# One block for recurrence and FFN, FFN weights loaded ahead over the dead gate weights, output rows packed three blocks to a bank

**Profiler page.** The page is one execution under the profiler, slowest core; times in us unless marked ns, Lnnn a source line. Parts: engine busy times, 40 slices in busy tenths (PEclk is TensorE's granted clock), DMA queues, the critical chain, the costliest instruction groups (busy, mean ns, idle before and its releaser), DMA issues. The chain is left out here.

```text
span 781.7 us, 14152 instructions; the slowest of 8 cores (773.5 to 781.7 us)
## 1 busy us (share of the span) xinstructions
PE 731.8 (94%) x5836; PEld 664.4 (85%) x5836; DVE 396.0 (51%) x1073; ACT 259.3 (33%) x553; POOL 48.5 (6%) x66
## 2 busy tenths in 40 slices
PE   6799999999899999999999999999997799999990
PEld 3477885666699999999999999999997799999990
DVE  0466666455408049770689418891386344443001
ACT  4655436645512124232243222341231222222001
POOL 0244021201030000000000000000000100000000
PEclk9799999999979999999999999999998889999996
DMA  8976295866533317251274412544052989998902
GB/s 256 287 228 186 57 244 163 276 216 196 160 61 108 135 55 217 75 175 48 80 228 123 137 55 83 174 122 136 1 146 72 321 266 260 266 261 236 261 10 31
DMA packets 39200, 125.32 MB, mean 160 GB/s; under 512 B 4384, under 2 KB 9280, under 8 KB 39136
## 3 DMA queue, kind: packets, MB, share of 16 engines
q1 hardware_dynamic: 38720, 123.58, 53.6%
q0 software_dynamic: 416, 0.84, 0.6%
HBM read 122.22 MB, written 1.68 MB: 158 GB/s over the span
## 5 line engine op out<-in xcount | busy, mean ns | idle before, releaser
L1274 PE MATMUL ps<-h_own,w_raw 128*128 128x148 f32 x768 | 101.4, 290 | 0.6 <-DMA w_raw<-in_w_za 0.6
L1274 PEld LDWEIGHTS ps<-h_own,w_raw 128*128 128x128 f32 x768 | 97.9, 190 | 0.8 <-issue 0.8
L1733 PE MATMUL ps<-h,w_ffn 128*128 128x148 f32 x704 | 92.6, 295 | 3.9 <-DVE h L1802 3.4
L1733 PEld LDWEIGHTS ps<-h,w_ffn 128*128 128x128 f32 x704 | 91.7, 195 | 4.9 <-issue 3.6
L185 DVE TENSOR_TENSOR w_lo<-w_to_split,w_hi 128x1024 fp32r<-128x1024 f32 x29 | 35.0, 1219 | 107.7 <-ACT w_hi L176 107.7
L208 PE MATMUL ps<-h_hi,w_hi 128*128 128x352 f32 (+3 forms) x256 | 76.9, 300 | 1.7 <-PEq L255 1.7
L208 PE MATMUL ps<-w_hi,h_hi 128*128 128x256 f32 (+2 forms) x268 | 76.8, 286 | 0.0
L209 PE MATMUL ps<-w_lo,h_hi 128*128 128x256 f32 (+2 forms) x268 | 76.7, 286 | 0.0
L210 PE MATMUL ps<-w_hi,h_lo 128*128 128x256 f32 (+2 forms) x268 | 76.4, 285 | 0.0
L210 PE MATMUL ps<-h_hi,w_lo 128*128 128x352 f32 (+3 forms) x256 | 76.0, 297 | 0.0
L209 PE MATMUL ps<-h_lo,w_hi 128*128 128x352 f32 (+3 forms) x256 | 75.8, 296 | 0.0
(11 more groups left out here) (296 smaller groups left out, 1284.7 us busy)
## 6 DMA issues: line engine op xcount, KB each, us to landing
w_raw<-in_w_ada SPq DMA_DIRECT2D x48, 512.0 KB, 6.2
w_ffn<-in_w_up SPq DMA_DIRECT2D x44, 512.0 KB, 5.6
w_to_split<-in_w_gate SPq DMA_DIRECT2D x24, 512.0 KB, 5.4
w_ffn<-in_w_down SPq DMA_DIRECT2D x16, 512.0 KB, 5.4
x_then_keys_values<-in_x_t SPq DMA_DIRECT2D x8, 578.0 KB, 11.2
w_raw<-in_w_q SPq DMA_DIRECT2D x8, 512.0 KB, 6.1
w_raw<-in_w_rf SPq DMA_DIRECT2D x8, 512.0 KB, 5.1
w_raw<-in_w_rb SPq DMA_DIRECT2D x8, 512.0 KB, 6.0
```

Source lines behind the costliest of these rows:

```text
L1274: m = nc.tensor.matmul(PS[:, bank, i * NO:(i + 1) * NO], w[:, k, :], HO[:, k, :], start=k == 0, stop=k == KC - 1)
L1733: m = nc.tensor.matmul(up_bank(i), w[:, k, :], H2[:, k, :], start=k == 0, stop=k == KC - 1)
```

**Timings so far.**

- median of 3 runs: 780.41 us (779.48 to 783.25)
- the profiled execution: 783.52 us
- its span, slowest core (core 2): 781.7 us
- spans of the 8 cores: 773.5 to 781.7 us
- TensorE (PE) busy: 731.8 us, 94%
- VectorE (DVE) busy: 396.0 us, 51%
- ScalarE (ACT) busy: 259.3 us, 33%
- last merge ends: 603.89 us
- first up product starts: 623.84 us

**Reference program.**

```python
o_rec = rmsnorm(o_f + o_b[:, ::-1], r_gain) * jax.nn.silu(rg)      # per recurrent head
merged = jax.nn.sigmoid(za) * attn + jax.nn.sigmoid(zr) * rec      # 8 blocks of 128, one per head
x = x + g1 * (merged @ w_o)                                        # 1024 x 1024
h = rmsnorm(x, norm2) * (1.0 + sc2) + sh2
...
u = h @ w_up                                                       # 1024 x 5632
u = up[:, :-2] * conv_w[0] + up[:, 1:-1] * conv_w[1] + up[:, 2:] * conv_w[2] + conv_b
a, b = jnp.split(u, 2, axis=-1)
x = x + g2 * ((jax.nn.silu(a) * b) @ w_down)                       # 2816 x 1024
y = rmsnorm(x, final_norm)
```

**Change tried.** Recurrence and FFN return their five engine programs, and one block runs the first and then the second on each engine. The FFN's tiles are placed from the address where the tiles of the gate weights and of the split h begin (`mix_at`), up to where the recurrence's own begin; so SyncE can load `w_o` blocks 4 and 5 once the last gate unit is used, ahead of `zr` and `za` of the last head, and `w_o` 6 and 7 and the first 8 up units right behind `x_own`, during the last head. Output blocks 0 to 2 share PSUM bank 0, blocks 3 to 5 bank 1; 6 and 7 have banks 2 and 3. The products that don't need the last merge are done as 18 ahead of `outputs`, 2 behind it, 11 behind `squares`: 31 where 28 stood. ScalarE makes one small square root ahead of the last head's output. Squares of blocks 0 to 5 are summed on GpSimd, and TensorE multiplies that sum and blocks 6 and 7 by the ones. The recurrence no longer waits at its end for the states' stores.

```diff
-WO_AHEAD = 4
+WO_BANK = (0, 0, 0, 1, 1, 1, 2, 3)
+WO_AHEAD = (18, 20, 31)
...
+    _early = [("wo", j, "ffn") for j in (4, 5)] if _h == RH - 1 else []
+    UNITS += ... if _v else _own[:4] + _early + _g[:2] + _own[4:] + _g[2:]
+UNITS += [("wo", j, "raw") for j in range(4)] + [("wo", j, "ffn") for j in (6, 7)]
 END_C = len(UNITS)
-UNITS += [("wo", j, "raw" if j < WO_AHEAD else "ffn") for j in range(KC)] + [("up", j, "ffn") for j in range(2 * FB)]
+UNITS += [("up", j, "ffn") for j in range(2 * FB)]
...
             for h in range(RH):                                  # recurrence, SyncE
+                if h == RH - 1:
+                    st.load_to(sp, UNIT_AT["rg", h] + 1)
+                    sp.wait_ge(st.used["split"], NSPLIT)
                 st.load_to(sp, UNIT_AT["za", h] + 1)
...
-            st.load_to(sp, END_C + WO_AHEAD)
+            st.load_to(sp, UNIT_AT["wo", 3] + 1)
             st.wait_used(sp, "za", RH - 1)
             sp.dma_start(HO[:, :, :], a["x_own"]).then_inc(t["x_own_in"], 16)
             sp.dma_start(t["OM"][:, :], a["own_mask"]).then_inc(t["x_own_in"], 16)
+            st.load_to(sp, END_C + RINGS["ffn"] - 4)
             states_out(RH - 1)
-            sp.wait_ge(state_st, 16 * RH)
...
                 if h == RH:                                      # recurrence, TensorE
                     ...
-                    for j in range(WO_AHEAD):
-                        w, _ = st.raw_unit(pe, "wo", j)
-                        for k in range(KC - 1):
-                            nc.tensor.matmul(PS[:, j, 0:NO], w[:, k, :], ATT[:, k, :], start=k == 0, stop=False)
+                    t["output_rows"](0, WO_AHEAD[0])
...
                 if h:
                     outputs(h - 1)
+                if h == RH:
+                    t["output_rows"](WO_AHEAD[0], WO_AHEAD[1])
...
                 if h:
                     squares(h - 1)
+                if h == RH:
+                    t["output_rows"](WO_AHEAD[1], WO_AHEAD[2])
...
                 else:                                            # recurrence, ScalarE
                     own_keys(h - 1)
+                    nc.scalar.activation(EARLY[:, :], t["eps"][:, :], ACT.Sqrt)
                 if h:
                     take_out(h - 1)
...
+        for j in range(1, 6):                                    # FFN, GpSimd
+            pool.wait_ge(sq_ok, j + 1)
+            if j > 1:
+                pool.wait_ge(part_sum, j - 1)
+            nc.gpsimd.tensor_tensor(SQ[:, 0, :], SQ[:, 0, :], SQ[:, j, :], ALU.add).then_inc(sum_ok if j == 5 else part_sum, 1)
...
+    def output_rows(n0, n1):
+        for n in range(n0, n1):
+            j, k = divmod(n, KC - 1)
+            w, _ = st.raw_unit(nc.tensor, "wo", j)
+            bank, c = place(j)
+            nc.tensor.matmul(PS[:, bank, c:c + NO], w[:, k, :], ATT[:, k, :], start=k == 0 and c == 0, stop=False, skip_group_check=True)
...
-            for j in range(KC):                                  # FFN, TensorE
-                if j >= WO_AHEAD:
-                    pe.wait_ge(wo_ok, j - WO_AHEAD + 1)
+        def last_rows(j0, j1):
+            for j in range(j0, j1):
                 w, used = st.raw_unit(pe, "wo", j)
-                for k in range(KC - 1 if j < WO_AHEAD else 0, KC):
-                    m = nc.tensor.matmul(PS[:, j % WO_AHEAD, 0:NO], w[:, k, :], ATT[:, k, :], start=k == 0, stop=k == KC - 1)
+                bank, c = place(j)
+                m = nc.tensor.matmul(PS[:, bank, c:c + NO], w[:, KC - 1, :], ATT[:, KC - 1, :], start=False, stop=True, skip_group_check=True)
                 m.then_inc(used, 1)
-                if j:
-                    pe.wait_ge(sq_ok, j)
-                    nc.tensor.matmul(PS[:, B_SS, 0:NO], t["ones"][:, :], SQ[:, (j - 1) % 2, :], start=j == 1, stop=False).then_inc(ss_done, 1)
...
+        pe.wait_ge(t["merged_ok"], RH)
+        last_rows(0, 3)
+        ahead = WO_AHEAD[2]
+        for j in range(3, KC):
+            output_rows(max(ahead, 7 * j), 7 * j + 7)
+            last_rows(j, j + 1)
+        pe.wait_ge(sum_ok, 1)
+        nc.tensor.matmul(PS[:, B_SS, 0:NO], t["ones"][:, :], SQ[:, 0, :], start=True, stop=False)
+        for j in range(6, KC):
+            pe.wait_ge(sq_ok, j + 1)
+            m = nc.tensor.matmul(PS[:, B_SS, 0:NO], t["ones"][:, :], SQ[:, j, :], start=False, stop=j == KC - 1)
+        m.then_inc(ss_done, 1)
```

More of the change, by code:

```diff
@@ L114 @@
 UNIT_AT = {u[:2]: n for n, u in enumerate(UNITS)}
+NSPLIT = sum(u[2] == "split" for u in UNITS)
 RING_AT = [sum(v[2] == u[2] for v in UNITS[:n]) for n, u in enumerate(UNITS)]
@@ L237, in build @@
         t["OM"], t["x_own_in"] = sb("own_mask", [P, NO]), sem("x_own_in")
+        mix_at = -(-nc.sbuf_base // 32) * 32
         with ExitStack() as mixers:
@@ L279, in _ @@
                         second[4](dve)
+            rec_at = nc.sbuf_base
             with ExitStack() as s:
[L281 to L285, removed]
+                first = recurrent_phase(nc, a, o, t, st, allocator(s), sem)
+                second = ffn_phase(nc, a, o, t, st, mix_at, rec_at, sem)
+                with nc.Block() as block:
+                    @block.sync
+                    def _(sp):
+                        first[0](sp)
+                        second[0](sp)
+                    @block.gpsimd
+                    def _(pool):
+                        first[1](pool)
+                        second[1](pool)
+                    @block.scalar
+                    def _(act):
+                        first[2](act)
+                        second[2](act)
+                    @block.tensor
+                    def _(pe):
+                        first[3](pe)
+                        second[3](pe)
+                    @block.vector
+                    def _(dve):
+                        first[4](dve)
+                        second[4](dve)
 def key_chunks():
@@ L1667, in ffn_phase, with sync, states_in, states_out @@
-def ffn_phase(nc, a, o, t, st, sb, sem):
-    PS, vec, MOD, A2, ATT = t["PS"], t["vec"], t["MOD"], t["A2"], t["ATT"]
+    def sync(sp):
+        def states_in(h):
+            if h >= 2:
+                sp.wait_ge(sp_ok, h - 1)
+            sp.dma_start(S0[:, h % 2, :, :], a["state"][h]).then_inc(s0_in, 16)
+        def states_out(h):
+            sp.wait_ge(sf_ok, h + 1)
+            sp.dma_start(o["state"][h], SF[:, h % 2, :, :]).then_inc(state_st, 16)
+        sp.dma_start(CM[:, :], a["c_causal"]).then_inc(const_in, 16)
+        states_in(0)
+        states_in(1)
+        for h in range(RH):
+            if h == RH - 1:
+                st.load_to(sp, UNIT_AT["rg", h] + 1)
+                sp.wait_ge(st.used["split"], NSPLIT)
+            st.load_to(sp, UNIT_AT["za", h] + 1)
+            if h:
+                states_out(h - 1)
+            if 1 <= h < RH - 1:
+                states_in(h + 1)
+        st.load_to(sp, UNIT_AT["wo", 3] + 1)
+        st.wait_used(sp, "za", RH - 1)
+        sp.dma_start(HO[:, :, :], a["x_own"]).then_inc(t["x_own_in"], 16)
+        sp.dma_start(t["OM"][:, :], a["own_mask"]).then_inc(t["x_own_in"], 16)
+        st.load_to(sp, END_C + RINGS["ffn"] - 4)
+        states_out(RH - 1)
@@ new lines, in gpsimd @@
+    def gpsimd(pool):
+        pool.dma_start(MASK[:, :], a["pad_mask"]).then_inc(mask_in, 16)
+        pool.dma_start(HEADS[:, :], a["c_heads_at"]).then_inc(mask_in, 16)
+        nc.gpsimd.memset(KB[:, :], 1.0).then_inc(set_ok, 1)
+        for dst, src in ((t["XH"], HH), (t["XL"], HL)):
+            nc.gpsimd.memset(dst[:, :, 0, OA[1] - OA[0]:96].bitcast(F32), 0.0)
+            for s, r0, (c0, c1) in ((0, 0, OA), (0, 96, C2), (1, 0, (C0[0], C1[1])), (1, 96, OC)):
+                m = nc.gpsimd.tensor_copy(dst[:, :, s, r0:r0 + c1 - c0], src[:, :, c0:c1].bitcast(F32))
+        m.then_inc(tiles_ok, 1)
@@ new lines, in tensor, with gates, own, transposes @@
+    def tensor(pe):
+        def gates(h, i):
+            if h and i == 0:
+                pe.wait_ge(gate_out, 3 * h)
+                pe.wait_ge(v_out, NTILE * ((h - 1) // 2 + 1))
+            if i == 2:
+                pe.wait_ge(part_ok, h + 1)
+            wh, wl = st.parts("gate", 3 * h + i, P)
+            st.wait_split(pe, "gate", 3 * h + i)
+            mid = G0[0] + CUT
+            for b, c, (c0, c1) in (((B_G0, 0, (G0[0], mid)), (B_G, 0, (mid, C0[1]))), ((B_G, C0[1] - mid, (C1[0], G1[1])),), ((B_G0, CUT, (G2[0], C2[1])),))[i]:
+                for k in range(KC):
+                    m = three_pass(nc, PS[:, b, c:c + c1 - c0], wh[:, k, :], wl[:, k, :], HH[:, k, c0:c1], HL[:, k, c0:c1], k == 0, k == KC - 1)
+            m.then_inc(st.used["split"], 1)
+        def own(h, name, bank, i):
+            w, used = st.raw_unit(pe, name, h)
+            for k in range(KC):
+                m = nc.tensor.matmul(PS[:, bank, i * NO:(i + 1) * NO], w[:, k, :], HO[:, k, :], start=k == 0, stop=k == KC - 1)
+            m.then_inc(used, 1)
+        def transposes(h):
+            pe.wait_ge(keys_ok, h + 1)
+            if h:
```

(274 more changed lines are left out.)

705 lines of the change are left out of this document (197 added, 508 removed).

**Estimate beforehand.** One chain from the last head's masks to the first up product, shared by VectorE, ScalarE and TensorE, was taken to set the time. The blocks' end moving 9.5 us earlier gave 771.2 us, range 768.5 to 774.5.

**Effect.** Change in run time: -1.2%.

| | before | after |
|---|---|---|
| median | 780.32 us (4 runs) | 772.36 us (4 runs) |
| ratio, after to before | | 0.9882 (95% interval 0.9856 to 0.9907) |
| profiled execution | 783.52 us | 770.37 us |
| its span, slowest core | 781.7 us | 768.5 us |
| masks of the last head ready, to first up product, the 8 cores | 28.82 to 30.94 us, median 29.35 | 19.32 us on seven, 19.33 on one |

The ratio puts the gain at 9.2 us (7.3 to 11.2 by its interval). One of the four executions after took 885.07 us, with four cores at about 0.80 of the clock; it counts in the median and not in the ratio. The masks are ready when VectorE ends the last of the masked scores, from which `outputs` can start.

The account below looks back on a forecast made before the run.

Parts of the forecast that it names:

- the stretch it was worked out for: The one chain from the last head's masks to the first up product, forecast to shorten by 9.5 us in all.
- The outputs start 2.4 us sooner: After the last head's masks: TensorE, with 18 products ahead, is free at 595.1 us instead of 597.5 or so.
- The early square root is worth 0.7 us: Before the last merge: the 1.28 us table load leaves the path, about half a microsecond of it already hidden.
- The last merge is 3.1 us earlier: End of the last head's merge: near 600.8 us instead of 603.89 us.
- The clock stays full: TensorE's wait for the last merge: 13 products instead of idling hold the full clock, which before fell to 0.57, then 0.50.
- 33 products at 0.258 us follow the merge, 8.5 us: Output blocks behind the last merge: 601.0 to 609.5 us, where 36 products, squares' sums and waits took 14.8 us.
- Its way to the other side: Strongest counter-case: zr and za delayed by 4 us, 33 products at half clock taking 16.2 us; about 782.6 us.
- Putting 1 MB ahead of zr and za: Last head's weight loads: the two units put ahead may cost zr and za up to 1 us.
- The tail keeps its 4.8 us: Behind the output blocks: the squares' tail, root and scaling of h keep 4.8 us and their low clock.
- GpSimd's sum is ready in time: Behind the merge: GpSimd's sum of the squares of blocks 0 to 5 should be done before block 7 is.
- The up and down products are left alone: Phases behind the chain: solid TensorE work that the change was to leave unchanged.
- End of the blocks 9.5 us earlier: End of the output blocks: moves from 618.98 to 609.5 us, 9.5 us in all.

**Why the prediction was right.**

The forecast was 771.2 us (768.5 to 774.5). Measured were 772.36 us, and 771.1 us by the ratio of 0.9882 to 780.32. That the number is so close is in part luck: the stretch it was worked out for gained 0.5 us more on the median core than forecast, 0.3 us lay between its sum (780.4 - 9.5 = 770.9) and the forecast, and the up and down products, which were to be left alone, gave back 1.2 us.

**The main cause.** From the last head's masks (VectorE's masked scores, which the last head's output products wait for) to the first up product the kernel took 29.35 us (median of 8 cores), and takes 19.32 us now. These 10.03 us, less the 1.2 us that the up and down products give back, are 8.8 us, and the ratio has 9.2 (7.3 to 11.2). 3.06 us of it lie ahead of the last merge, 6.98 us between it and the last output product, where the TensorE of the changed kernel runs 8.62 us without a wait at full clock. Two conditions hold together there, and neither suffices: with the new order of products and the early root alone the old kernel had 24.77 us and a ratio of 0.9936; with the early loads, the banks, one block and the early root, but the old order, 24.10 us and 0.9935; with everything but the early loads, and 28 products ahead for 31, 25.85 us and 0.9965.

**The outputs start 2.4 us sooner, as 18 products and not 28 stand ahead of them.** Right: 2.52 us behind the masks became 0.05 us, 2.47 us.

**The early square root is worth 0.7 us.** Right: with the old order but the early root, masks to merge took 8.16 us instead of 8.87. The load itself took 1.28 us, and the rest of it had been hidden. The Trainium skill's page "ScalarE activation tables: per-element evaluation and per-set limits" (section "What a function is on this engine") has two functions of different sets one load of 1283 ns apart, and the trace agrees with 1.28 us.

**The last merge is 3.1 us earlier.** 3.06 us: 2.47 + 0.71, less 0.1 us by which the last head's output products themselves take longer (2.04 us from the first to the end of the last on core 2, 1.93 before).

**The clock stays full because TensorE works while it waits for the merge.** Right, and shown: with TensorE idle for 2.69 us in that wait, the clock of the next two windows of 2 us was 0.65 and 0.50, and 43 products took 12.81 us; with 11 products thrown away in the same wait it stayed at 1.00, and 44 took 11.39. The fall costs 1.67 us there. "TensorE: Matmul & The Clock Gate" of the Trainium skill (Part 1) has two levels of the clock, 1.2 and 2.4 GHz, and 0.50 and 1.00 are these.

**33 products at 0.258 us follow the merge, 8.5 us.** Right: 8.62 us. But the prediction took for granted that their weights are there and counted the early loads only as a danger to zr and za. That was the largest thing it didn't price: with 28 products ahead and the weights loaded only behind the merge, TensorE waited 2.4 to 3.9 us for output block 4, the clock fell behind that wait, and merge to last product took 15.16 us instead of 8.62. Its way to the other side, 33 products at half clock, has 16.2 us where its own 0.258 us doubled gives 17.0; nothing came to rest on it.

**Putting 1 MB ahead of zr and za, two weight units of the last head, costs up to 1 us.** It cost nothing. On core 2 zr landed in 4.8 us instead of 3.8 and za in 6.3 instead of 4.9, but the last head kept its pace: from its first products with raw weights (the units rf and rb) to its masks it took 25.39 us, 25.38 before, and TensorE waited for no weight there on any of the 8 cores.

**The tail keeps its 4.8 us, and GpSimd's sum is ready in time.** Right: 4.89 us from the last output product to the first up product, 4.88 before. Giving the sums back to TensorE made the stretch 1.60 us longer, so the move to GpSimd is part of the 6.98 us.

**The up and down products are left alone.** This step missed: they take 138.27 us, 137.04 before (medians). They wait for nothing, but more of them run at the low clock. In the old kernel the clock had mostly fallen while TensorE waited for the first scaled block, a mean of 0.71 to 1.00 in the 4 us ahead of the first up product, and was 0.77 in the 10 us behind it (median); now it is 0.98 to 1.00 ahead and 0.66 behind, and 10 us at 0.11 of the clock less are 1.1 us of work. The one core of the old kernel that had 0.66 there took 138.47 us, as the cores of the changed kernel do. The prediction had the low clock stay as it was.

**End of the blocks 9.5 us earlier.** Right: core 2, on which it was computed, gained 9.50 us from masks to first up product; the median core gained 10.0, as its old stretch was 0.5 us longer.

**What adds up, and what is open.** Of the 6.98 us behind the merge the runs price the sums (1.60), the three products fewer (3 x 0.25 = 0.75) and one fall of the clock as it was in the changed kernel (1.67), which leaves 2.96. The fall was longer in the old kernel. Windows of its core 2 (PE, PEld, DVE, ACT, POOL busy, clock, DMA share, GB/s):

```profile
604.00:606.00 2.00, 1.33 (x4) 1.00 (x4) 0.85 (x4) 0.32 (x1) 0.00 (x0) 0.50 0.30 88
606.00:608.00 2.00, 1.94 (x8) 1.94 (x8) 0.57 (x3) 0.35 (x3) 0.00 (x0) 0.50 1.00 377
608.00:610.00 2.00, 2.00 (x8) 1.68 (x8) 0.50 (x2) 0.64 (x2) 0.00 (x0) 0.50 1.03 389
610.00:612.00 2.00, 2.00 (x13) 2.00 (x13) 0.00 (x0) 0.00 (x0) 0.00 (x0) 0.75 1.07 260
```

TensorE was busy for 1.33 + 1.94 + 2.00 and some 1.0 us at half clock, 6.3 us; at full clock that is half, so an estimate for the fall is 3.1 us. Core 2 gained 15.07 - 8.62 = 6.45 us behind the merge, and 1.60 + 0.75 + 3.1 leaves 1.0 us for the 0.3 us between the blocks, the short waits for squares and, on other cores, a wait for weights; these were not taken apart. The single block was not tried apart from the placement of the ring, which needs it. Six output blocks share two PSUM banks; "PSUM — Partial Sum Buffer" of the Trainium skill (the four PSUM rules) says that a second start flag in a bank clears the marks of a group that is still open, which is why only the first product of a bank has it. No run here shows the other case.

**What to carry to other kernels.**

A wait of 2.69 us cost TensorE its own length here and then 1.67 us of clock behind it, so keep back products that depend on nothing and spend them in the wait, rather than all ahead of it where they hold up the chain (10 of 28 products did that here, for 2.47 us). But they buy little if the next products then wait for weights: look for the space that died earlier, and load into it before the dependency ends. Price both together: the new order with the early root gave 5.0 of the 9.2 us on its own, and everything but the new order 5.1 (by the ratios 0.9936 and 0.9935). And look at what follows a wait that you leave: where the clock falls later, it falls on useful work (1.2 us here).

**What the runs showed that I had not expected.**

- The clock came back soon: behind 2.69 us of idle time it stood at 0.50 between 604 and 606 us on one core and was at 0.99 between 606 and 608 us, so a fall cost 1.67 us where 4 to 6 had been expected.
- Several short waits of TensorE (0.94, 0.76, 0.45 and 0.42 us within 5.1 us) left the clock at 1.00 on one core. On another, two waits of 0.94 and 0.77 us had it at 0.67 between 604 and 606 us already, and 0.50 followed; yet a third had the same two, then 0.44 and 1.46 us, and stayed at 1.00. What decides between them stays open.
- The ten units that SyncE issued during the last head took 10.3 (two of w_o) and 14.5 us (eight of up, median) each to land on core 2. Between 600 and 610 us the DMA engines moved 326 to 385 GB/s beside a TensorE that was busy throughout.
